# Expert weights of a mixture of experts loaded as neighbouring rows per partition, with the feature order of tokens and activations changed to match

## The edit

Each partition now gets neighbouring rows of a weight tile: two of gate and up, four of down. Both make one run of 16384 bytes per partition. With that the k-th product of a gate or up tile contracts over rows 2p + k, and that of a down tile over rows 4p + k, so the tokens' features (`x3`), the modulation vectors, the norm's weights, the router's weights and the hidden activations are picked in the same order, with a column step of 2 or 4 in the operands of the TensorE instructions. Three small loads, two small transposes and two small copies are added at the start of the program.

```diff
+def pair_rows(k):
+
+    return slice(2 * P * (k // 2) + k % 2, 2 * P * (k // 2 + 1), 2)
...
+        vr3 = slot(4, 3840, 4096)
...
-        N_VEC1, N_VEC2 = 5, 7
+        N_VEC1, N_VEC2 = 8, 7
...
                 if kind == "d":
                     src = A["w_exp_down"][0, bass.ds(ex, 1), q * CH:(q + 1) * CH, :]
-                    src = src.rearrange("o (k p) n -> p (o k) n", p=P)
+                    src = src.rearrange("o (p k) n -> p (o k) n", p=P)
                     dst = dst.rearrange("p (k n) -> p k n", k=4)
                 else:
                     w = A["w_exp_gate" if kind == "g" else "w_exp_up"]
                     src = w[0, bass.ds(ex, 1), q * 2 * P:(q + 1) * 2 * P, :]
-                    src = src.rearrange("o (k p) n -> p (o k) n", p=P)
+                    src = src.rearrange("o (p k) n -> p (o k) n", p=P)
                     dst = dst.rearrange("p (k n) -> p k n", k=2)
...
-            sp.dma_start(wr, A["w_router"][0].rearrange("(k p) e -> p k e", p=P)).then_inc(d_wr, 16)
+            sp.dma_start(wr.rearrange("p (a b) e -> p a (b e)", b=2), A["w_router"][0].rearrange("(a p b) e -> p a (b e)", p=P, b=2)).then_inc(d_wr, 16)
...
+            for n, src in enumerate((A["pre_norm2"][0], A["b_mod"][0, 3 * D:4 * D], A["b_mod"][0, 4 * D:5 * D])):
+                pool.dma_start(vr3[4 * n:4 * n + 4, :], src.rearrange("(a b) -> a b", b=2 * P)).then_inc(d_vec1, 16)
...
-                    tr(B[0][:, 0:R1_ROWS], vr1[0:R1_ROWS, :], upper(R1_ROWS)).then_inc(S["p_vt"], 1)
+                    tr(B[0][:, 0:R1_ROWS], vr1[0:R1_ROWS, :], upper(R1_ROWS))
+                    tr(B[0][:, 128:140], vr3[0:12, 0:2 * P:2], upper(12))
+                    tr(B[0][:, 140:152], vr3[0:12, 1:2 * P:2], upper(12)).then_inc(S["p_vt"], 1)
...
-                    x = tr(B[b][:, q * P:(q + 1) * P], mrow[:, q * P:(q + 1) * P], idn)
+                    x = tr(B[b][:, q * P:(q + 1) * P], mrow[:, pair_rows(q) if r else slice(q * P, (q + 1) * P)], idn)
...
-                        x = tr(B[b][:, k * P:(k + 1) * P], x3[:, c, (4 * g + k) * P:(4 * g + k + 1) * P], idn)
+                        x = tr(B[b][:, k * P:(k + 1) * P], x3[:, c, pair_rows(4 * g + k)], idn)
...
-                        x = mm(B[6 + g][:, k * P:(k + 1) * P], x3[:, c, dk * P:(dk + 1) * P], psel[:, c, :],
+                        x = mm(B[6 + g][:, k * P:(k + 1) * P], x3[:, c, pair_rows(dk)], psel[:, c, :],
                                start=(c == 0), stop=(c == NLT - 1))
...
-                        x = tr(B[b][:, k * P:(k + 1) * P], hid[:, m, k * P:(k + 1) * P], idn)
+                        x = tr(B[b][:, k * P:(k + 1) * P], hid[:, m, k:CH:4], idn)
...
-                    v.tensor_copy(v1t, B[0][:, 0:R1_ROWS]).then_inc(S["v_vt"], 1)
+                    link(v.tensor_copy(v1t, B[0][:, 0:R1_ROWS]))
+                    halves = B[0][:, 128:152].rearrange("p (b n) -> p n b", b=2)
+                    link(v.tensor_copy(v1t[:, R_PRE2:R_PRE2 + 8].rearrange("p (a b) -> p a b", b=2), halves[:, 0:4, :]))
+                    v.tensor_copy(v1t[:, R_BMOD + 24:R_BMOD + 40].rearrange("p (a b) -> p a b", b=2), halves[:, 4:12, :])\
+                        .then_inc(S["v_vt"], 1)
```

## The program it belongs to

```python
D_MODEL, SEQ, N_EXPERTS, EXPERT_FF, CAP_FACTOR = 1024, 512, 16, 2048, 2

def ec_moe(h, w_router, w_gate, w_up, w_down):
    B, L, D = h.shape
    cap = CAP_FACTOR * L // N_EXPERTS                      # 64 tokens per expert
    aff = jax.nn.softmax((h @ w_router).astype(jnp.float32), axis=-1)
    g, idx = lax.top_k(jnp.swapaxes(aff, 1, 2), cap)
    xs = jax.vmap(lambda hb, ib: hb[ib])(h, idx)
    a = jnp.einsum('becd,edf->becf', xs, w_gate)
    u = jnp.einsum('becd,edf->becf', xs, w_up)
    ye = jnp.einsum('becf,efd->becd', jax.nn.silu(a) * u, w_down) * g[..., None].astype(h.dtype)
    return jax.vmap(lambda ib, yb: jnp.zeros((L, D), yb.dtype).at[ib.reshape(-1)].add(yb.reshape(-1, D)))(idx, ye)
```

## The kernel as it stood

| | us |
|---|---|
| median of 3 runs | 1444.48 (1444.11 to 1445.56) |
| the profiled execution | 1445.19 |
| its span | 1443.1 |
| TensorE matmuls busy | 1262.5 (87% of the span) |
| VectorE busy | 324.4 (22%) |
| ScalarE busy | 187.7 (13%) |
| DMA moved | 455.80 MB, mean 316 GB/s |

### One profiled run, no edit

The page is one execution under the profiler, slowest core; times in us unless marked ns, Lnnn a source line. Parts: engine busy times, 40 slices in busy tenths (PEclk is TensorE's granted clock), DMA queues, the critical chain, the costliest instruction groups (busy, mean ns, idle before and its releaser), DMA issues.

```text
span 1443.1 us, 13082 instructions
## 1 busy us (share of the span) xinstructions
PE 1262.5 (87%) x5399; PEld 550.8 (38%) x5399; DVE 324.4 (22%) x643; ACT 187.7 (13%) x378; POOL 33.6 (2%) x55
## 2 busy tenths in 40 slices
PE   6999999999994999788888888978888898897975
PEld 2444454457452534234232423423423243342321
DVE  5522500656335011020020110102102011010214
ACT  2410010013231011011000100101100010010102
POOL 1000010000000010000000000000000000000001
PEclk9999999998996999999999999999999998999998
DMA  8723331350407499999999999999999999999992
GB/s 323 265 93 140 117 117 59 117 193 41 177 0 291 166 422 415 418 418 414 422 415 419 418 415 422 415 419 418 415 422 415 419 418 415 421 415 419 417 415 97
DMA packets 85634, 455.80 MB, mean 316 GB/s; under 512 B 6292, under 2 KB 6392, under 8 KB 49506
## 3 DMA queue, kind: packets, MB, share of 16 engines
q1 hardware_dynamic: 85138, 455.18, 78.0%
q0 software_dynamic: 288, 0.06, 0.0%
q10 hardware_dynamic: 176, 0.09, 0.0%
HBM read 453.22 MB, written 2.10 MB: 316 GB/s over the span
## 4 chain that ended last, share of the span: by engine, by line
PE 60%; DMA 30%; DVE 6%; ACT 2%; issue 2%; SPq 0%; DVEq 0%; ACTq 0%
DMA ring<-in_w_exp_up 30%; PE B L996 15%; PE B L629 6%; PE B L972 5%; PE B L973 5%; PE B L939 4%; PE B L848 4%; PE B L715 3%; PE B L1038 2%; PE B L780 2%; PE B L673 2%; PE B L540 1%; PE B L579 1%; PE B L821 1%; DVE moe L1718 1%
## 5 line engine op out<-in xcount | busy, mean ns | idle before, releaser
L972 PE MATMUL B<-ring,moe 128*64 128x512 f32 x1024 | 474.0, 617 | 105.2 <-DMA ring<-in_w_exp_up 92.6
L973 PE MATMUL B<-ring,moe 128*64 128x512 f32 x1024 | 472.1, 618 | 0.0
L972 PEld LDWEIGHTS B<-ring,moe 128*64 128x64 f32 x1024 | 141.2, 142 | 265.0 <-issue 243.1
L996 PE MATMUL B<-ring,moe 128*64 128x512 f32 x1008 | 219.8, 594 | 0.3 <-DVE moe L1722 0.3
L1718 DVE TENSOR_TENSOR moe<-moe,B 64x512 f32<-64x512 f32 x64 | 43.8, 684 | 771.5 <-ACT moe L1247 770.3
L973 PEld LDWEIGHTS B<-ring,moe 128*64 128x64 f32 x1024 | 141.1, 142 | 145.5 <-issue 145.5
L996 PEld LDWEIGHTS B<-ring,moe 128*64 128x64 f32 x1008 | 71.0, 137 | 138.3 <-issue 137.8
L1247 ACT ACTIVATE moe<-B 64x512 f32<-64x512 f32 x64 | 37.9, 592 | 553.9 <-PE B L973 552.7
L629 PE MATMUL B<-ring 128*128 128x512 f32 x192 | 85.6, 605 | 0.0
L1038 PE MATMUL B<-moe 128*128 128x512 f32 x128 | 64.4, 618 | 9.7 <-DVE yacc L1711 7.9
L939 PE MATMUL B<-moe,xl 128*128 128x128 f32 x512 | 61.7, 281 | 2.4 <-DVE moe L1696 2.4
(11 more groups left out here) (288 smaller groups left out, 824.7 us busy)
## 6 DMA issues: line engine op xcount, KB each, us to landing
ring<-in_w_exp_gate SPq DMA_DIRECT2D x64, 2048.0 KB, 25.4
ring<-in_w_exp_up SPq DMA_DIRECT2D x64, 2048.0 KB, 27.4
ring<-in_w_exp_down SPq DMA_DIRECT2D x63, 2048.0 KB, 27.4
ring<-in_w_mod SPq DMA_DIRECT2D x12, 2048.0 KB, 7.6
ring<-in_w_in SPq DMA_DIRECT2D x6, 2048.0 KB, 7.9
ring<-in_w_out SPq DMA_DIRECT2D x2, 2048.0 KB, 7.7
xl<-in_x SPq DMA_DIRECT2D x1, 2048.0 KB, 21.4
ring<-in_pos SPq DMA_DIRECT2D x1, 2048.0 KB, 25.3
```

The costliest lines, as they stand in the source:

```text
L972: mm(gate, lhs, wg[:, k, cols], **flags)
L973: x = mm(up, lhs, wu[:, k, cols], **flags)
L996: x = mm(B[5][CAP * half:CAP * (half + 1), :], hdt[:, q // 2, k * P + at:k * P + at + CAP], wd[:, k, half * CH:(half + 1) * CH], start=(q ...
```

## Expected

The prediction took the expert part to be bound by reading the weights, bytes over DMA rate. From 1444.5 us it took 24 for faster loads and added 2 for steps and start: 1422 us, range 1413 to 1446.

## Measured

The edit saved 1.4% of the run time.

The kernel takes 1425.54 us (median of 4 runs, 1423.74 to 1426.25) against 1445.02 us before it (4 runs, 1444.11 to 1445.73): 19.5 us less, a ratio of 0.9863 with a 95% interval of 0.9847 to 0.9879. The profiled execution took 1423.74 us, with a span of 1421.6 us, 21.5 us under the span of before.

The account below looks back on a forecast made before the run.

Parts of the forecast that it names:

- What bounds the kernel: Expert part, about 490 to 1410 us: DMA never rests, TensorE lost 92.6 of 895 us waiting; time is bytes over rate.
- A fixed cost per piece: Weight loads: about 9 ns per piece, so 16384 bytes take about 611 ns, or 429 GB/s against 410 and 422.
- The split: Expert weight loads: of the 24 us gain, about 15 from down tiles and 9 from gate and up.
- The rest of the change: Column steps and program start: 2 us added to the time; slower TensorE work stays under its 92.6 us wait.
- Half as much again: Gathers (52.3 us) and hidden-activation turns (18.6 us), if half as slow again, cost TensorE 35 us, under its 92.6 us wait.
- the transposes ahead of the router: Strided transposes before the router may add another microsecond.
- The small loads and copies: Additional small loads and copies at the program's start cost under 1 us.
- The term of the loads: Busy stretch of 920 us, about 385 MB: at 429 GB/s it takes 897 us, a gain of 24 us.
- The way to the other side: Expert loads: 16384-byte pieces spread worse, say 405 GB/s, 951 us for 385 MB, kernel 1476 us; slower by over 0.2% given 0.14.
- the milder one: Expert loads: long pieces bring nothing over 8192 bytes, down alone gains, kernel about 1436 us; no chance of its own given.

## Looking back

### Why the prediction was right

The prediction gave 1422 us, as a gain of 24 us in the loads less 2 us for the rest, with a range of 1413 to 1446. Measured were 1425.5 us. Its steps one by one:

- **What bounds the kernel.** The forecast read from the trace that from about 490 to 1410 us the DMA engines never rest and TensorE waits 92.6 us for up tiles, so that the expert part lasts bytes over rate. This held. With the change the last wait for an up tile ended 22.7 us earlier (1369.72 us instead of 1392.45), and the span came out 21.5 us shorter.
- **A fixed cost per piece.** Down tiles moved at 410 GB/s in pieces of 4096 bytes and gate and up tiles at 422 in pieces of 8192. Over 16 engines (16 x bytes / rate) that is 159.8 and 310.6 ns a piece, of which 9.0 ns (2 x 159.8 - 310.6) do not grow with its bytes; doubling the step once more (310.6 + 2 x 150.8) gives 612 ns and 428 GB/s for 16384 bytes (the forecast, from rounded terms, had 429), and the trace after shows 428 in both stretches read. **This is the main cause of the outcome.** It was isolated: with every row going from the same address of memory to the same partition as after the change, but laid down there in reverse order and so in pieces of 8192 and 4096 bytes again, the rates went back to 422 and 409 GB/s and the kernel to 1448.4 us, 22 to 23 us above the changed one. In the profiled executions the stream of expert loads, from the request for the three down tiles that open it to the end of the last wait for an up tile, took 905.5 us before, 883.6 us after the change, and 905.8 us with the old pieces.
- **The split.** The forecast gave about 15 us to down and 9 to gate and up; its own terms give 14 (313 - 299) and 10 (608 - 598). With only the down weights in long pieces the kernel took 1432.7 us (13.0 less than the 1445.8 of its comparison), with only gate and up 1438.8 us (7.0 less, with the small additions in it). They add up to 20.0 against 19.5 for the whole. The stream of loads got 13.0 and 9.1 us shorter in these two, against 22.0 for the whole, so each part of the loads is about 1 us under its own term.
- **The rest of the change.** The forecast allowed 2 us for stepped operands and the start. With the old loads and all the steps the kernel took 1446.3 against 1445.8 us, an interval of -0.01 to +0.26%, so its 2 us are neither needed nor excluded. Half as much again had been thought possible for gathers and turns; their matmuls went from 275 to 281 ns and from 279 to 287 ns, and the transposes ahead of the router, of which it said that they may add another microsecond, from 274 to 285 ns, 0.4 us for all 32. The small loads and copies were put at under 1 us. TensorE waited 3.1 us for them, but only half a microsecond was left at the first expert weights, as below.
- **What was too large** is the net sum, 22 us against 19.5 measured. The term of the loads was mis-sized by its rate: at 428 instead of 429 GB/s its 385 MB take 899.5 us where they took 921, a gain of 21.5 and not 24, and the profiled executions show 22.0. They also show 0.8 us gained ahead of the stream and 1.2 us lost behind it, which makes the 21.5 us between their spans. The medians differ by 2 us less: the profiled execution was the fastest of its four (1423.74 us, the others 1425.03 to 1426.25), and no trace shows what the others lost.
- **Luck.** That 22 forecast and 21.5 in the spans lie so close is in part luck: an estimate 2 us too high for the loads met an allowance 1.6 us too high for the rest, of which the traces show 0.4 us (1.2 lost less 0.8 gained). Both the loss and the gain go with the granted clock. The 64 products of the router took 7.5 us instead of 9.1, at a clock of 1.00 where the kernel before had 0.50 (443 to 445 us). With the old pieces and all the steps they took 9.0 us again, so the change does not assure this gain. Behind the stream, the last turns and the first of the last 64 down products ran at a clock of 0.50 from 1380.5 to 1383.5 us, and these 64 took 14.64 us instead of 13.98. In four other kernels with parts of the change, some with long pieces and one with none, they took 15.4 to 15.6 us. As only one execution of the kernel before is traced, whether the change has a part in it is open. The range of 1413 to 1446 reached above the 1444.5 of the kernel before, so the time alone says little for the mechanism; the rates and the kernels above do.
- **The way to the other side**, long pieces that spread worse over the memory or the engines, at 405 GB/s, did not occur; nor did the milder one, in which 16384 bytes bring nothing over 8192 and gate and up gain nothing.

The wait at the start, in the timeline of TensorE in the kernel after (start, us, line, what, idle before and what ended it):

```profile
12.74 0.40 PE L522 MATMUL B<-cst_sb,ring 80*128 80x80 f32 x1 [3.14 <-DMA ring<-in_b_mod]
...
20.72 13.99 PE L532 MATMUL B<-ring 64*128 64x512 f32 x16 [2.00 <-ACT ring L1087]
...
35.78 5.05 PE L551 MATMUL B<-ring,moe 128*32 128x512 f32 x32 [1.08 <-DVE moe L1346]
```

Before the change the transpose of the small vectors ran at 9.37 us without a wait; with three more loads on GpSimd's queue it waits until 12.74 us, and the 16 products of the filter's taps begin at 20.72 instead of 18.73 us. At the following products of the spectrum only half a microsecond is left of it (40.83 instead of 40.27 us on the chain), and the first weights after the mixing part are asked for at 435.87 instead of 435.34 us. Most of it is gone within the 32 products ahead of those, which took 6.47 us from 33.80 before and take 5.05 from 35.78; the granted clock is 1.00 in both, and what paced them is open.

### What to carry to other kernels

Where the DMA engines are busy all the time, look at the rate by kind of tile, not at the mean: two kinds that differ only in the length of a piece give the cost of a piece, and with it what longer ones would bring. A contraction can be summed in any order of its rows, so the rows of a weight tile can go to the partitions in the order that makes the longest run, if the other operand is picked in the same order; a step in columns cost TensorE little here and nothing in time that the noise lets one see, as it had the loads to wait for. The kind with the shortest pieces gained most here: a third of the bytes made three fifths of the gain in the loads (13.0 of 22.0 us).

### What the runs showed of the hardware

- **A piece costs about 9 ns beside its bytes, even at several KB.** From 159.8 ns at 4096 bytes and 310.6 at 8192, 150.8 ns are for 4096 bytes and 9.0 ns for the piece. The bytes alone would then move at 16 x 4096 / 150.8 = 434.6 GB/s, an estimate (the rates are rounded to 1 GB/s, which leaves 433 to 436), and 428 is within 2% of it, so longer pieces have little left to give. Whether the 9 ns are spent in the DMA engines or in handing them the pieces, no run tells apart. By the Trainium skill, "DMA: Bandwidth & Descriptors", section "Specifications", the ceiling of the fabric into the on-chip memory is 435 GB/s. The estimate from these rates agrees with it.
- **The time that a DMA is asked for is shorter with fewer pieces.** The four loads of down tiles issued together took the queue's issuer 24.02 us before the change and 24.19 us with the old pieces at the new addresses, but 8.68 us after it (start, duration, what; before, old pieces, after):

```profile
706.27 24.02 SPq L380 DMA_DIRECT2D ring<-in_w_exp_down  x4
```

```profile
708.84 24.19 SPq L386 DMA_DIRECT2D ring<-in_w_exp_down  x4
```

```profile
702.31 8.68 SPq L386 DMA_DIRECT2D ring<-in_w_exp_down  x4
```

  The median time from issue to landing hardly moved (27.4 us before, 27.0 after). This is time of the issuing engine, which has nothing else to do here. No run changes it alone, but it did not set the rate of gate and up: tiles asked for in 0.37 us each before the change (from 751.12 us on) still moved at 421 to 424 GB/s (770 to 785 us).
- **A column step slows the weight loads of TensorE's transposes, by a step of 2 floats as much as by 4.** The step is one in the columns of the turned tile. With only the down part changed (step 4 in the turns of the hidden activations) these loads took 205 ns instead of 143:

```profile
L981 PEld LDWEIGHTS B<-cst_sb,moe 128*128 128x128 f32 x120 | 18.0, 205 | 10.5 <-issue 6.6 <-DVE moe L1718 3.9
```

  The transposes ahead of the router got a step of 2, and their loads went from 140 to 207 ns (before, then after; 395 to 470 us):

```profile
L880 PEld LDWEIGHTS B<-cst_sb,xl 128*128 128x128 f32 x32 | 3.6, 140 | 2.4 <-DVE xl L1639 1.3 <-issue 1.1
```

```profile
L891 PEld LDWEIGHTS B<-cst_sb,xl 128*128 128x128 f32 x32 | 4.2, 207 | 2.3 <-DVE xl L1654 1.3 <-issue 0.9
```

  The loads of the gathers, which are products, took 192 ns without a step and 196 ns with a step of 2. By the Trainium skill, "SBUF — State Buffer", section "Door 1: The DMA port swizzle (why `[64,N]` ≈ `[32,N]`)", accesses to the same 16-byte line run at full bandwidth with at least two hits to a line, and a stride is free up to 4 fp32 elements. The gathers agree with that at 2 elements (4 ns more). The transposes do not, at 2 (67 ns more) or at 4 (62 ns more), and the measurement decides. No run here shows why a load without a step takes 140 ns in a transpose and 192 ns in a product.
